# Eight of 48 modulation pieces computed in a later norm, and a weight split placed after two updates

**Trace summary.** One profiled execution on the slowest core, in us unless ns is written; L12 is line 12 of the kernel. 1 busy time (PEld: TensorE's weight loads), 2 busy tenths in 40 slices (PEclk: granted clock), 3 DMA queues, 4 the chain that ended last, 5 costly groups with the idle time before them and its releaser, 6 DMA issues.

```text
span 1946.1 us, 27501 instructions
## 1 busy us (share of the span) xinstructions
PE 1878.7 (97%) x11332; PEld 1579.9 (81%) x11332; DVE 1006.0 (52%) x1209; ACT 800.1 (41%) x998; POOL 122.0 (6%) x116
## 2 busy tenths in 40 slices
PE   7999999999999999999999999999999989999998
PEld 5778895877898788867887778888887977988898
DVE  5666465566665526664434522233326585565664
ACT  5444435444535533164322522222226435355543
POOL 3000111200003201000000100000001010000000
PEclk8999999999999999999999999999999999999998
DMA  8996476699543322002233243332225311556651
GB/s 242 333 313 249 152 245 255 216 285 299 203 162 109 120 92 87 22 1 83 87 108 108 66 114 90 105 88 106 89 85 173 130 65 63 179 149 186 189 193 59
DMA packets 289291, 287.00 MB, mean 147 GB/s; under 512 B 8699, under 2 KB 265362, under 8 KB 283051
## 3 DMA queue, kind: packets, MB, share of 16 engines
q1 hardware_dynamic: 286856, 279.88, 45.2%
q0 software_dynamic: 2112, 5.68, 0.9%
q10 hardware_dynamic: 227, 0.06, 0.0%
HBM read 283.07 MB, written 2.38 MB: 147 GB/s over the span
## 4 chain that ended last, share of the span: by engine, by line
PE 86%; DVE 5%; ACT 3%; POOL 3%; DMA 1%; issue 1%; ACTq 0%; SPq 0%; DVEq 0%; POOLq 0%
PE PS L1669 19%; PE PS L1670 19%; PE PS L1671 18%; PE PS L1709 12%; PE PS L1710 6%; PE PS L1797 2%; PE PS L2248 1%; POOL X L602 1%; DVE WLO L1069 1%; PE PS L2210 1%; DMA RAW<-in_ffn_w_gu_dram 1%; POOL SQ L586 1%; PE PS L2236 1%; ACT PB L960 1%; PE PS L2197 1%
## 5 line engine op out<-in xcount | busy, mean ns | idle before, releaser
L1069 DVE TENSOR_TENSOR WLO<-RAW,WHI 128x2048 fp32r<-128x2048 f32 x210 | 485.1, 2311 | 420.9 <-ACT WHI L654 420.6
L654 ACT ACTIVATE WHI<-RAW 128x2048 fp32r<-128x2048 f32 x210 | 400.5, 1908 | 257.8 <-PE PS L1671 242.7
L1669 PE MATMUL PS<-AHL,WHI 128*128 128x512 f32 (+1 forms) x1424 | 488.1, 343 | 2.4 <-DVE AHL L1160 2.0
L1670 PE MATMUL PS<-AHL,WHI 128*128 128x512 f32 (+1 forms) x1424 | 481.7, 338 | 0.0
L1671 PE MATMUL PS<-AHL,WLO 128*128 128x512 f32 (+1 forms) x1424 | 481.5, 338 | 0.0
L1709 PE MATMUL PS<-AHL,WHI 128*128 128x512 f32 x1056 | 381.6, 405 | 8.8 <-DVE AHL L1160 4.2
L1669 PEld LDWEIGHTS PS<-AHL,WHI 128*128 128x128 f32 x1424 | 270.6, 190 | 37.7 <-issue 6.1
L1710 PE MATMUL PS<-AHL,WLO 128*128 128x256 f32 x1056 | 297.3, 281 | 0.0
L1670 PEld LDWEIGHTS PS<-AHL,WHI 128*128 128x128 f32 x1424 | 270.8, 190 | 29.6 <-issue 1.4
L1671 PEld LDWEIGHTS PS<-AHL,WLO 128*128 128x128 f32 x1424 | 270.7, 190 | 29.0
L1709 PEld LDWEIGHTS PS<-AHL,WHI 128*128 128x128 f32 x1056 | 201.6, 191 | 80.9 <-issue 32.8
(11 more groups left out here) (276 smaller groups left out, 1916.8 us busy)
## 6 DMA issues: line engine op xcount, KB each, us to landing
RAW<-in_w_in_dram SPq DMA_DIRECT2D x98, 512.0 KB, 4.4
MRAW<-in_w_mod_dram SPq DMA_DIRECT2D x48, 1024.0 KB, 6.5
RAW<-in_ffn_w_gu_dram SPq DMA_DIRECT2D x88, 512.0 KB, 7.2
RAW<-in_w_gate_up_dram SPq DMA_DIRECT2D x88, 512.0 KB, 4.9
RAW<-in_ffn_w_down_dram SPq DMA_DIRECT2D x44, 512.0 KB, 4.3
RAW<-in_w_down_dram SPq DMA_DIRECT2D x44, 512.0 KB, 3.8
RAW<-in_w_out_dram SPq DMA_DIRECT2D x24, 512.0 KB, 4.5
RAW<-in_w_o_attn_dram SPq DMA_DIRECT2D x16, 512.0 KB, 3.9
```

The source lines that it names most:

```text
L654: act.activation(WHI[:, c % RING, :], RAW[:, c % RING, :], ACT.Copy).then_inc(S("hi_done"), 1)
L1069: dve.tensor_tensor(WLO[:, c % RING, :], RAW[:, c % RING, :], WHI[:, c % RING, :].bitcast(F32), ALU.subtract)\
L1669: pe.matmul(out, whi, xhi, start=first, stop=False, skip_group_check=shared)
L1670: pe.matmul(out, whi, xlo, start=False, stop=False, skip_group_check=shared)
```

**Old kernel.**

- median of 3 runs: 1949.31 us (1948.81 to 1949.44)
- profiled execution: 1947.86 us, its span 1946.1 us
- mean granted TensorE clock: 0.984
- TensorE busy: 1878.7 us, 97%
- VectorE busy: 1006.0 us, 52%
- ScalarE busy: 800.1 us, 41%
- share of TensorE in the chain that ended last: 86%
- HBM read: 283.07 MB, mean 147 GB/s with the writes

**Reference program.**

```python
mod = (silu_c @ w_mod[layer] + b_mod[layer])[:, None, :]      # w_mod[layer]: 1024 x 6144
mod_c = silu_cc @ w_mod[layer] + b_mod[layer]
shift1, scale1, gate1, shift2, scale2, gate2 = jnp.split(mod, N_MOD, axis=-1)
...
h = modulate(rms_norm_2(x, norm_mix[layer]), shift1, scale1)  # first projection's input
q, k, v, hy, g = jnp.split(h @ w_in[layer], PROJ_SPLITS, axis=-1)
...
x = x + gate1 * x_mix
x = x + gate2 * swiglu_2(modulate(rms_norm_2(x, norm_ffn[layer]), shift2, scale2),
                         w_gate_up[layer], w_down[layer])
```

**Change tried.** The pieces that make up scale2 and gate2 of layer 1 (the last 8 of 48) leave the gate-up stages, where 10 pieces are left in the first and 8 in the second. They get buffers of their own (MLATE), loads in layer 0's last stage (dn0), the PSUM bank 1, and a place in the norm ahead of qkv1: one piece before the last square's sum, one before the norm rows, six after them. The row is copied behind the first tile of qkv1 and turned behind the third; the additions and the last part of GM follow on VectorE. The input tiles 4 to 7 wait for the pieces whose buffers they overwrite. The ROPE table's load waits for the sixth late piece. VectorE's split of qkv1's second weight tile moves from the last step of dn0 behind the first two tiles' updates of X. A small load's semaphore is merged with another's.

```diff
+LATE = MODS - 8
+MAIN = LATE - HALVES // 2      # HALVES = 0
+GU_MODS = 10
...
+        MLATE = [at(f"MLATE{n}", [P, 4, 512], off * K) for n, off in enumerate((104, 160, 168, 176, 184, 192, 96, 112))]
+        MROW2 = at("MROW2", [P, 512], 142 * K)
...
+            def late_load(n):
+
+                if n == 0:
+                    sp.wait_ge(S("pe_done"), FIRST["dn0"])
+                elif n == 1:
+                    sp.wait_ge(S("hs_lo"), 3 * (FT // 2))
+                elif n == 5:
+                    sp.wait_ge(S("h"), 3 * FT)
+                    sp.wait_ge(S("late"), 160)
+                elif n == 6:
+                    sp.wait_ge(S("pe_done"), FIRST["dn0"])
+                src = d["w_mod_2"][1][P * n:P * n + P, 4096:6144]
+                sp.dma_start(MLATE[n][:, :, :], src.rearrange("p (b n) -> p b n", b=4)).then_inc(S(f"mod_raw{n}"), 16)
...
+                if layer == 1:
+                    sp.wait_ge(S("mod_used"), MAIN + HALVES + 6)
+                sp.dma_start(ROPE[:, :, :], d["rope"]).then_inc(S("tables"), 16)
...
                 for j in range(6):
+                    if layer == 1 and j < 2:
+                        for n in ((0, 5, 6, 7), range(1, 5))[j]:
+                            late_load(n)
                     load(None, FIRST[f"qkv{layer}"] + j, cols(win, 2 * P * j), by_k(KT))
...
                 for k in range(KT):
+                    if inst == 2 and k == 4:
+                        act.wait_ge(S("mod_used"), MAIN + HALVES + 7)
                     act.wait_ge(S("xm"), KT * inst + k + 1)
...
+                    if layer == 1 and q == 0:
+                        late_rows(MAIN + HALVES + 8, MROW2)
...
             def down(stage, inst, hb, shi, slo, n):
                 def body(i, j, c):
-                    split_w(i, c + AHEAD)
+                    if inst != 2 or i is not None or j < FT // 2 - 1:
+                        split_w(i, c + AHEAD)
...
                 def low(k):
+                    if inst == 2 and k in (0, 4):
+                        dve.wait_ge(S("mod_used"), MAIN + HALVES + (1 if k == 0 else 8))
                     dve.wait_ge(S("act_hi"), KT * a_inst + k + 1)
...
+                    if q == 3 and layer == 1:
+                        late_columns(1, 2, 2)
+                        dve.wait_ge(S("mod_ev"), 12)
+                        gain_columns(1, 1)
...
                     gated_update(acc(m, nt), m, 40, "xd")
+                    if layer == 0 and m == 1:
+                        split_w(None, FIRST["qkv1"] + AHEAD - 1)
...
+            def late_modulation(*ns):
+
+                for n in ns:
+                    pe.wait_ge(S(f"mod_raw{n}"), 16 * late_loads(n, HALVES, 8))
+                    if n == 0:
+                        pe.wait_ge(S("xd"), 4)
+                    at = 10 + 32 * n - 10
+                    for b in range(4):
+                        last = pe.matmul(PS[32 * b:32 * b + 32, 1, :], SC[:, at:at + 32], MLATE[n][:, b, :],
+                                         start=n == 0, stop=n == 7)
+                    last.then_inc(S("mod_used"), 1)
...
-                    if inst == 0 and 7 <= j < 21:
+                    if inst == 0 and 7 <= j < GU_MODS + 7:
...
-                    elif inst == 1 and 6 <= j < 18:
-                        modulation(j + 30)
+                    elif inst == 1 and 6 <= j < MAIN - GU_MODS - 16:
+                        modulation(j + GU_MODS + 16)
...
             for layer in range(2):
                 nt = TB if layer == 0 else TX
-                norm_sums(8 + 2 * layer, 4, SQ2, range((0, 6)[layer], KT))
...
+                else:
+                    norm_sums(10, 4, SQ2, range(6, KT - 1))
+                    late_modulation(0)
+                    norm_sums(10, 4, SQ2, range(KT - 1, KT))
+                    late_modulation(1)
+                    norm_rows(10)
+                    late_modulation(2, 3, 4, 5, 6, 7)
...
+                    if q == 2 and layer == 1:
+                        mod_turn(2, 1, MROW2)
```

More of the change, by code:

```diff
@@ L172, with late_loads @@
 MODS = 2 * MODC
+HALVES = 0
+LATE = MODS - 8
+MAIN = LATE - HALVES // 2
+GU_MODS = 10
 def mod_slot(t):
[L177 to L181, removed]
+    if t < GU_MODS + 6:
+        return (t if t < GU_MODS else t + 14 - GU_MODS) % 3
+    if t < GU_MODS + 17:
+        return 3 + (t - GU_MODS - 6) % 4
+    return t - GU_MODS - 17 if t < GU_MODS + 22 else (t - GU_MODS - 22) % 3
+def late_loads(slot, halves, chunks):
+    main = sum(mod_slot(t) == slot for t in range(MAIN))
+    return main + sum(h % 5 == slot for h in range(halves)) + sum(n == slot for n in range(chunks))
 def mod_turns(t):
@@ L396, in filter_tables @@
             if layer == 0:
-                eng.wait_ge(S("mod_used"), MODS)
+                eng.wait_ge(S("mod_used"), MAIN)
             else:
@@ L445, in mod_load @@
                     sp.wait_ge(S("bias_out"), 16)
-                elif t == 31:
+                elif t == GU_MODS + 17:
                     sp.wait_ge(S("a_pv"), 4)
@@ L469, in body @@
                             mod_load(j - 6)
-                        elif j >= 11:
+                        elif 11 <= j < GU_MODS + 8:
                             mod_load(j - 8)
                     if layer == 1 and j == 0:
-                        for t in range(31, 36):
+                        for t in range(GU_MODS + 17, GU_MODS + 22):
                             mod_load(t)
-                    if layer == 1 and 7 <= j < 19:
-                        mod_load(j + 29)
+                    if layer == 1 and 7 <= j < MAIN - GU_MODS - 15:
+                        mod_load(j + GU_MODS + 15)
                 if layer is None:
@@ L488, in body @@
                     if stage == "ffn1_dn" and i is None and j < 3:
-                        mod_load(14 + j)
+                        mod_load(GU_MODS + j)
                     if stage == "ffn2_dn" and j == 0:
@@ L514, in tables @@
                         sp.dma_start(flat, spectrum_rows[:, row:row + n, :].rearrange("p a n -> p (a n)")).then_inc(S("tables"), 16)
-                for dst, src in ((IDFT[:, :, :], d["idft"].rearrange("(t p) n -> p t n", p=P)),
-                                 (ROPE[:, :, :], d["rope"])):
-                    sp.dma_start(dst, src).then_inc(S("tables"), 16)
+                sp.dma_start(IDFT[:, :, :], d["idft"].rearrange("(t p) n -> p t n", p=P)).then_inc(S("tables"), 16)
+                if layer == 1:
+                    sp.wait_ge(S("mod_used"), MAIN + HALVES + 6)
+                sp.dma_start(ROPE[:, :, :], d["rope"]).then_inc(S("tables"), 16)
             sp.dma_start(IDENT[:, :], d["ident"]).then_inc(S("in_ident"), 16)
@@ L523, in _ @@
             plain("b1_in", d["w_in"][0])
-            for t in range(17, 20):
+            for t in range(GU_MODS + 3, GU_MODS + 6):
                 mod_load(t)
             plain("b1_out", d["w_out"][0])
-            for t in range(20, 31):
+            for t in range(GU_MODS + 6, GU_MODS + 17):
                 mod_load(t)
@@ L577, in _ @@
                 pool.dma_start(dst, src).then_inc(S("in_bias"), 16)
-            pool.dma_start(SINK[:, 0, :], d["sinks"].broadcast_to([P, 8])).then_inc(S("in_sink"), 16)
+            pool.dma_start(SINK[:, 0, :], d["sinks"].broadcast_to([P, 8])).then_inc(S("in_bias"), 16)
             def add_squares(count, n_norm):
@@ L668, in mod_rows, with late_rows @@
             def mod_rows():
-                act.wait_ge(S("mod_used"), MODS)
+                act.wait_ge(S("mod_used"), MAIN)
                 act.activation(MROW[:, :], PS[:, 7, :], ACT.Copy).then_inc(S("mod_row"), 1)
+            def late_rows(used, rows):
+                act.wait_ge(S("mod_used"), used)
+                act.activation(rows[:, :], PS[:, 1, :], ACT.Copy).then_inc(S("mod_row"), 1)
             def filter_sine(layer, l):
@@ L812, in _ @@
                 mixed_hi(3)
-                act.wait_ge(S("mod_used"), 31)
+                act.wait_ge(S("mod_used"), GU_MODS + 17)
                 root_table()
@@ L1082, in mod_columns, with mod_sums, late_columns, gain_columns @@
             def mod_columns():
-                g, row, _ = PAR_AT["b_mod_2"]
                 rows = PS[:, 5, :].rearrange("p (c b x) -> p b c x", c=4, b=4)
                 dve.wait_ge(S("mod_tr"), 1)
[L1087 to L1093, removed]
+                for t in range(0, MAIN, 8):
+                    mod_sums(rows, t // MODC, t % MODC // 8)
+            def mod_sums(rows, layer, r):
+                g, row, _ = PAR_AT["b_mod_2"]
+                bias = PAR[:, g, row + 48 * layer:row + 48 * layer + 48].rearrange("p (r b c) -> p r b c", r=3, b=4)
+                mods = MOD[:, layer, :, :].rearrange("p (r b c) v -> p r b c v", r=3, b=4)
+                for v in range(2):
+                    dve.tensor_tensor(mods[:, r, :, :, v], rows[:, :, :, 6 * layer + 2 * r + v], bias[:, r, :, :], ALU.add)\
+                       .then_inc(S("mod_ev"), 1)
+            def late_columns(bank, turn, r):
```

(61 more changed lines are left out.)

**Estimate beforehand.** The prediction took TensorE to bound the kernel at both places touched. It summed -8.8 + 6.0 - 1.8 - 1.6 + 0.5 = -5.7 us, to 1943.6 us, with a range of 1940.8 to 1947.6 us.

**Outcome.** Change in run time: -0.41%.

| | kernel before | changed kernel |
|---|---|---|
| median, 12 runs each | 1947.85 us (1945.96 to 1952.49) | 1940.60 us (1938.34 to 1944.93) |
| ratio | | 0.9959, 95% interval 0.9952 to 0.9967 |
| profiled execution | 1947.86 us, span 1946.1 us | 1944.93 us, span 1943.1 us |
| median of the mean granted clock | 0.984 (profiled execution) | 0.987 |

The change makes the kernel faster by 7.25 us by the medians, by 8.0 us by the ratio (0.0041 x 1949). The profiled execution of the changed kernel was its slowest of the twelve: its clock also fell for longer in a norm that the change does not touch.

The account below looks back on a forecast made before the run.

Parts of the forecast that it names:

- That the moved split would not reach TensorE: VectorE's split of qkv1's second weight tile: needed a whole projection later, so it should not reach TensorE; no term.
- That the loads would not reach TensorE: Late pieces' loads: they go into a stretch with little traffic and should not reach TensorE; no term.
- The price of a piece in the gate-up stages, 1.1 us: First block's gate-up stages: each piece removed saves 1.1 us, eight pieces 8.8 us.
- never pauses: First block's gate-up stages: TensorE bounds the kernel there and has no pauses.
- Pieces 0 and 1, ahead of the last sum and of the norm rows, nearly free: Norm ahead of qkv1: two pieces fall into TensorE's waits of 1.05 and 1.07 us, costing almost nothing.
- The six other pieces at 1.0 us each: Between the norm rows and qkv1's first product: six pieces delay the product by 6 x 1.0 = 6.0 us.
- The clock: Norm ahead of qkv1: filled waits keep 2.4 GHz, giving back 1.8 us of norm rows and 1.6 us of first products.
- Turning the row, 0.5 us: Turning the late pieces' new row adds some 0.5 us.
- The other side, a clock that still falls and 1955.0 us: Norm: six pieces at 1.2 GHz cost 12 us, nothing returns, late load adds 2 us; slower by over 0.2%: chance 0.08.

Follow-up runs that it names:

- second profile: The changed kernel run once more, unedited, as base for the other runs: 1941.37 us against 1949.79 us of the kernel before, ratio 0.9959.

**Why the prediction was wrong.**

The main cause is the one forecast: eight modulation pieces left places in the gate-up stages at which TensorE does not wait, and cost less where they went. With eight stand-ins of the same shape put back into those stages, and no load, the kernel took 1947.99 us in place of 1941.37 us; with the late pieces left out altogether it took 1938.51 us. Taking the pieces out is worth about 9.6 us in the traces. Computing them late costs 2.5 us in the traces of before and after: 5.3 us for six pieces and 0.4 us for turning their row, less 3.2 us that the clock gives back.

But the change was forecast at -5.7 us, to 1943.6 us with a range of 1940.8 to 1947.6 us, and measured at -7.25 us, 1940.60 us, just below the range. Of the 3.0 us between the two times, 1.5 us lie in the base: the forecast started from 1949.31 us, the median of three runs, and the median of twelve is 1947.85 us. The other 1.5 us lie in the change. Point by point:

- **That the moved split would not reach TensorE: the step that failed.** It was argued from the reader of the split tile, which needs it a projection later, and not from what stood behind the split on VectorE. There stood the updates of X, whose squares TensorE was waiting for. Moved alone in the kernel before, the split took away the whole wait of 1.76 us. Put back in the changed kernel, it made the wait 2.25 us in place of 0.52 us, and the kernel took 1942.51 us. The profile's row of the wait was there to read ahead of the change. In the sum the split was 0; it is -1.7 to -1.8 us.
- **That the loads would not reach TensorE: this failed too, by less.** The stretch has little traffic before, but the pieces' loads filled it, and the next weight tile landed later. ScalarE waited for it ahead of the squares, and TensorE waited 0.52 us for the first square where it had no wait without these loads. In the sum the loads were 0; they are +0.5 us in this trace. Split and loads together make 1.76 us of wait into 0.52 us, -1.2 us. (In the kernel with the stand-ins the tile had landed in time, and there was no wait.)
- **The price of a piece in the gate-up stages, 1.1 us, was too small.** The two traces move apart by 1.2 us on average at each of eight places: -9.6 us and not -8.8. The forecast took the 1.20 us between the neighbours' starts less the 0.1 us that they lie apart without a piece. It left out what follows: the first product behind the piece takes 0.34 us to the next start (106.43 to 106.77) in place of 0.23 us. That TensorE "never pauses" in these stages is also not quite so, as it waits once in the second, 2.83 us for VectorE, but none of the eight pieces stood there.
- **Pieces 0 and 1, ahead of the last sum and of the norm rows, nearly free: right.** The steps from the sums ahead of piece 0 to the last sum, and from there to the norm rows, take 1.70 and 1.50 us in both kernels.
- **The six other pieces at 1.0 us each: a little too much.** Back to back they take 5.29 us, 0.88 us each. The profile has eight records of 0.59 us for the four matmuls of a piece, in two groups of four; those of a group start within 0.02 us, the groups 0.43 us apart. The Trainium skill says in "TensorE: Matmul & The Clock Gate", Part 3, that small tiles of the array can run several matmuls at once. By that the trace agrees: eight of 0.59 us one after the other would be 4.7 us.
- **The clock: right, and the most useful term.** The granted clock stayed at 1.00 where it had been at 0.55. The norm rows gave back 1.80 us, as forecast, and the first products 1.4 us of 1.6. With all eight pieces behind the rows, and the two waits empty, it fell again to 0.53, the rows took 2.78 us in place of 1.93, and the kernel took 1944.48 us. The same in all eight profiles: the clock fell here in the four with empty waits and in none of the four with filled ones. The Trainium skill says in the same page, Part 1, that a gate sets this clock by how busy TensorE has been recently; the trace agrees, the fall comes behind two waits of 1.05 and 1.07 us and not when they are filled. The point at which it falls is not fixed: with the late pieces left out, and with the split moved alone, the rows still took 2.00 us, TensorE then waited 0.95 us for VectorE, and the products behind were the slow ones. So that the rows gave back just 1.80 us is partly luck of the execution that was read.
- **Turning the row, 0.5 us: right.** By the products counted in order, it costs 0.4 us.
- **The other side, a clock that still falls and 1955.0 us, did not come.** The kernel with all pieces behind the rows shows that clock, and even it stayed below the kernel before, with a ratio of 0.9969.
- **Not in the sum at all:** layer 1's gate-up loop, whose work is unchanged, took 2 us longer (next but one section).

The terms from the traces are -9.6 - 1.2 + 2.5 + 2.1 = -6.2 us, so the errors partly cancelled; the medians say -7.25 us and the ratio -8.0 us (6.4 to 9.4). The rest, 1 to 2 us, was not isolated. The clock falls at other stretches too, at places and for lengths that change from one execution to the next, and with it the times of one kernel spread over 6 us. An estimate from the granted clocks shows that the rest can lie there: their mean is 0.9842 over 37 executions of the kernel before and 0.9870 over 17 of the changed one, and the missing share of the time is 31 and 25 us. Of these 6 us, 3.2 us are the norm ahead of qkv1. Why the clock should fall less elsewhere is not shown.

**What to carry to other kernels.**

Short work without a deadline is worth trying in the short waits of the bounding engine, ahead of work that would otherwise run at the half clock: here two fillers of 1 us not only cost nothing, they kept 2.4 GHz for what followed. When an instruction is moved, ask what stood behind it on its own engine and who waited for that, and not only who reads its result. Price a small piece by the distance between the starts some products ahead of it and behind it, with it and without it. Before work is put back as stand-ins, look whether one of them falls into a wait: it will cost nothing there. And before a small difference of two medians is read as the price of an edit, compare the stages that the edit does not touch.

**What the runs showed of the hardware that was not expected.**

Layer 1's gate-up loop ran about 2% slower in four profiles out of eight, at a granted clock of 1.00. Windows of 20 us of TensorE there (stretch, length, busy time and count, PEclk, DMA share, GB/s), of the changed kernel's first profile:

```profile
1800.00:1820.00 20.00, 20.00 (x115) 1.00 0.73 204
1820.00:1840.00 20.00, 20.00 (x115) 1.00 0.60 170
```

and of the kernel before:

```profile
1800.00:1820.00 20.00, 20.00 (x117) 1.00 0.65 180
1820.00:1840.00 20.00, 20.00 (x117) 1.00 0.75 204
```

Over the stage this is 2.1 us. The slow pace was in both profiles of the changed kernel, in the one with all pieces behind the rows and in the one with the split put back, which all have the same number of TensorE instructions. It was in none of the other four: the kernel before, the split alone, the late pieces left out, and the stand-ins. So in eight profiles it goes with the program; what in the program does it was not tried.

It is not the only place with two paces. In the two gate-up stages that hold the modulation pieces a wide product and a narrow one take 0.347 or 0.354 us from start to start, also at a clock of 1.00, and in every profile the pace changes over at most of the places where one piece stands between two weight tiles. In the kernel before, 14 such pairs took 4.85 us ahead of the piece at 105.44 us (100.14 to 104.99) and 4.95 us behind it (106.89 to 111.84). And there one program had both: the same tiles, ahead of the first piece, in the changed kernel's first and second profile:

```profile
52.00:64.00 12.00, 12.00 (x72) 1.00 1.11 343
```

```profile
52.00:64.00 12.00, 12.00 (x70) 1.00 1.11 338
```

So a program alone does not fix the pace, and that it followed the program in layer 1 may not hold in every execution.
